# Input normalisation and the query, key, value product as one stage

### Which function is being tuned?

```python
def run_trunk(x, meta_tokens, ln_in_g, ln_in_b, params):
    ...
    h = layer_norm(jnp.concatenate([meta, x], axis=1), ln_in_g, ln_in_b)
    ...
def encoder_layer(x, lp, cos, sin):
    proj = x @ lp['w_in']                                   # 1024 -> 1664 + 768 columns
    y_rwkv = rwkv7_bidir(proj[..., :RWKV_IN_WIDTH], ...)
    y_attn = axial_gqa(proj[..., RWKV_IN_WIDTH:Q_END], proj[..., Q_END:AK_END], proj[..., AK_END:], ...)
    mix = jnp.concatenate([y_rwkv, y_attn], axis=-1) @ lp['w_out']
    ...
def rms_heads(x, g):
    return x * lax.rsqrt(jnp.mean(x * x, axis=-1, keepdims=True) + QK_EPS) * g.astype(F32)

def axial_gqa(pq, pk, pv, q_gain, k_gain, cos, sin):
    q = apply_axial_rope(rms_heads(_heads(pq.astype(F32)), q_gain), cos, sin)
    k = apply_axial_rope(rms_heads(_heads(pk.astype(F32)), k_gain), cos, sin)
    ...
```

### What does the change do?

One stage `front` in place of `project` and `qkv`.

The function `front` replaces `project` and `qkv` and runs ahead of `columns`. The operations on a tile keep their shapes and engines. In a slot t each engine works on several tiles: TensorE transposes tile t and multiplies tile t-1, while the norm and rotation belong to tile t-2 and the input normalisation to tiles t+1 and t+2. Loops are unrolled. The first three weight slots lie in `w_in` and the two output buffers.

```diff
+def front(nc, d, hT):
+    W_SLOTS = 3
...
+        raw = [w_in[:, :], out[:, 0, :], out[:, 1, :]]
...
+        def slots(step):
+            for t in range(-2, LAST + 3):
+                step(t)
...
             def _(sp):
+                def load_w(k):
+                    wait(sp, w_lo_done, k + 1 - W_SLOTS)
+                    sp.dma_start(raw[k % W_SLOTS], d["w_in"][k * P:(k + 1) * P, RWKV_IN:IN_WIDTH]).then_inc(w_loaded[k % W_SLOTS], 16)
+
+                load(0)
+                load(1)
+                for to, of in ((ln_g[:, :], d["ln_in_g"].partition_broadcast(P)), (ln_b[:, :], d["ln_in_b"].partition_broadcast(P)),
+                               (ident[:, :], d["ident"])):
+                    sp.dma_start(to, of).then_inc(ln_loaded, 16)
+                for k in range(W_SLOTS):
+                    load_w(k)
+                load(2)
+                for k in range(W_SLOTS, KT):
+                    load_w(k)
...
+                def step(t):
+                    if 0 <= t < NT:
+                        sp.wait_ge(hn_done, t + 1)
+                        sp.dma_start(d["h"][t * P:(t + 1) * P, :], hn[:, t % 2, :]).then_inc(h_stored[t % 2], 16)
+                    if is_tile(t + 3) and t >= 0:
+                        load(t + 3)
+                    if is_tile(t - 2):
+                        sp.wait_ge(out_done, t - 1)
+                        sp.dma_start(d["qkv"][(t - 2) * P:(t - 1) * P, :], out[:, t % 2, :]).then_inc(stored[t % 2], 16)
...
             def _(pool):
+                def step(t):
+                    if is_tile(t - 2):
+                        qk_root(t - 2)
+                    if t < 0 and is_tile(t + 2):
+                        root(t + 2)
+                    if is_tile(t + 1):
+                        shift(t + 1)
+                    if t >= 0 and is_tile(t + 2):
+                        root(t + 2)
+                    if is_tile(t - 2):
+                        swap(t - 2)
...
             def _(act):
+                def step(t):
+                    if is_tile(t - 2):
+                        squares(t - 2)
                     if is_tile(t + 1):
+                        normalise(t + 1)
+                    if t == -1:
+                        for k in range(2):
+                            split(k)
+                    if t == 0:
+                        split(2)
+                        split(3)
                     if is_tile(t):
+                        round_off(t)
+                    if t == 0:
+                        for k in range(4, KT):
+                            split(k)
...
             def _(dve):
+                def step(t):
+                    if is_tile(t - 2):
+                        sums(t - 2)
                     if is_tile(t + 2):
+                        stat(t + 2)
                     if is_tile(t + 1):
+                        scale(t + 1)
+                    if t == 0:
+                        split(2)
+                        split(3)
                     if is_tile(t):
+                        rest(t)
+                    if is_tile(t - 2):
+                        norm_heads(t - 2)
+                    if is_tile(t + 2):
+                        centre(t + 2)
+                    if t == -1:
+                        split(0)
+                        split(1)
+                    if t == 0:
+                        for k in range(4, KT):
+                            split(k)
+                    if is_tile(t - 2):
+                        rotate(t - 2)
...
             def _(pe):
+                def product(t):
+                    q, cols = t % 2, slice(t * P, (t + 1) * P)
+                    pe.wait_ge(lo_done, 2 * (t + 1))
+                    wait(pe, qk_done, t - 1)
+                    wait(pe, v_done, t - 1)
+                    for k in range(KT):
+                        if t == 0:
+                            pe.wait_ge(w_lo_done, k + 1)
+                        for j, (x, w) in enumerate(((h_hi, w_hi), (h_hi, w_lo), (h_lo, w_hi))):
+                            for c, width in ((0, 512), (1, 256)):
+                                last = nc.tensor.matmul(mm[:, q, c, 0:width], x[:, k, cols], w[:, k, c * 512:c * 512 + width],
+                                                        start=(k == 0 and j == 0), stop=(k == KT - 1 and j == 2))
+                    last.then_inc(product_done, 1)
+
+                def step(t):
+                    if is_tile(t):
+                        turn(t)
+                    if is_tile(t - 1):
+                        product(t - 1)
...
-        project(nc, d, (h_hi, h_lo))
+        front(nc, d, (h_hi, h_lo))
         if upto >= 2:
             columns(nc, d, (h_hi, h_lo))
-        if upto >= 3:
-            qkv(nc, d, (h_hi, h_lo))
```

More of the change, by code:

```diff
@@ L108, in alloc @@
     return sb, ps, sem
-def project(nc, d, hT):
+def front(nc, d, hT):
     h_hi, h_lo = hT
+    NQK = 640
+    W_SLOTS = 3
+    LAST = NT
     with ExitStack() as ctx:
         sb, ps, sem = alloc(ctx, nc)
[L117 to L154, removed]
@@ new lines, in front @@
+        ident = sb("fr_ident", [P, P])
+        ln_g = sb("fr_ln_g", [P, D])
+        ln_b = sb("fr_ln_b", [P, D])
+        neg_half = sb("fr_neg_half", [P, 10])
+        x_in = sb("fr_x", [P, 2, D])
+        hn = sb("fr_hn", [P, 2, D])
+        stats = sb("fr_stats", [P, 2, 12])
+        mv = sb("fr_mv", [P, 2, 2])
+        rstd = sb("fr_rstd", [P, 2, 1])
+        nmr = sb("fr_nmr", [P, 2, 1])
+        w_in = sb("fr_w", [P, QKV])
+        w_hi = sb("fr_w_hi", [P, KT, QKV], F32R)
+        w_lo = sb("fr_w_lo", [P, KT, QKV], F32R)
@@ new lines, in front @@
+        cos = sb("fr_cos", [P, NT + 1, HEAD])
+        sin = sb("fr_sin", [P, NT + 1, HEAD])
+        gain = sb("fr_gain", [P, 2, HEAD])
+        square = sb("fr_square", [P, NQK])
+        ssq = sb("fr_ssq", [P, 2, 10])
+        qk_rstd = sb("fr_qk_rstd", [P, 2, 10])
+        qk = sb("fr_qk", [P, 2, NQK])
+        turned = sb("fr_turned", [P, 2, NQK])
+        out = sb("fr_out", [P, 2, QKV])
+        tp = ps("fr_tp", [P, 4, 512])
+        mm = ps("fr_mm", [P, 2, 2, 512])
+        raw = [w_in[:, :], out[:, 0, :], out[:, 1, :]]
@@ new lines, in front @@
+        half_made = sem("fr_half_made")
+        x_loaded = [sem("fr_x0"), sem("fr_x1")]
+        ln_loaded = sem("fr_ln")
+        qk_loaded = sem("fr_qk_const")
+        w_loaded = [sem(f"fr_w{k}") for k in range(W_SLOTS)]
+        w_hi_done = sem("fr_w_hi_done")
+        w_lo_done = sem("fr_w_lo_done")
+        stats_done = sem("fr_stats_done")
+        rstd_done = sem("fr_rstd_done")
+        nmr_done = sem("fr_nmr_done")
+        normed = sem("fr_normed")
+        gained = sem("fr_gained")
@@ new lines, in front @@
+        hn_done = sem("fr_hn_done")
+        tp_done = sem("fr_tp_done")
+        hi_done = sem("fr_hi_done")
+        lo_done = sem("fr_lo_done")
+        h_stored = [sem("fr_h_stored0"), sem("fr_h_stored1")]
+        product_done = sem("fr_product_done")
+        squared = sem("fr_squared")
+        ssq_done = sem("fr_ssq_done")
+        qk_rstd_done = sem("fr_qk_rstd_done")
+        qk_done = sem("fr_qk_done")
+        swap_done = sem("fr_swap_done")
+        v_done = sem("fr_v_done")
+        out_done = sem("fr_out_done")
@@ L156, in is_tile @@
+        stored = [sem("fr_stored0"), sem("fr_stored1")]
+        vec = sem("fr_vec")
         def is_tile(t):
-            return not isinstance(t, int) or 0 <= t <= NT
+            return 0 <= t <= LAST
+        def slots(step):
+            for t in range(-2, LAST + 3):
+                step(t)
         with nc.Block() as block:
@@ L161, in _, with load @@
             def _(sp):
[L162 to L166, removed]
+                def load(t):
                     wait(sp, normed, t - 1)
-                    sp.dma_start(x_in[:, q, :], d["x"][bass.ds(t * P, P), :]).then_inc(x_loaded[q], 16)
@@ L171, in store @@
[L171 to L183, removed]
@@ L184, in _ @@
-                sp.wait_ge(h_stored[0], 16 * (NT // 2))
-                sp.wait_ge(h_stored[1], 16 * (NT // 2))
+                    sp.dma_start(x_in[:, t % 2, :], d["x"][t * P:(t + 1) * P, :]).then_inc(x_loaded[t % 2], 16)
+                def load_w(k):
[3 more added lines that the diff above has]
+                load(1)
@@ new lines, in _ @@
+                for to, of in ((ln_g[:, :], d["ln_in_g"].partition_broadcast(P)), (ln_b[:, :], d["ln_in_b"].partition_broadcast(P)),
[6 more added lines that the diff above has]
+                    load_w(k)
+                for to, of in ((cos[:, :, :], d["cos"].rearrange("t p c -> p t c")), (sin[:, :, :], d["sin"].rearrange("t p c -> p t c")),
+                               (gain[:, 0, :], d["q_gain"].partition_broadcast(P)), (gain[:, 1, :], d["k_gain"].partition_broadcast(P))):
+                    sp.dma_start(to, of).then_inc(qk_loaded, 16)
@@ L187, in _ @@
+                slots(step)
+                for q in range(2):
+                    sp.wait_ge(h_stored[q], 16 * (NT // 2))
```

(144 more changed lines are left out.)

152 lines of the change are left out of this document (removed).

### What did one profiled run look like?

How to read it: one execution, slowest core, us unless ns; L and a number is a source line. 1 busy time by engine, 2 the same in 40 slices (tenths; PEclk the granted TensorE clock), 3 DMA queues, 4 the chain that set the end, 5 groups by cost and what they waited for, 6 DMA issues and landing times. The chain is left out here.

```text
span 2911.3 us, 56500 instructions
## 1 busy us (share of the span) xinstructions
PE 2616.4 (90%) x23399; PEld 2247.8 (77%) x23399; DVE 1397.7 (48%) x2263; ACT 804.9 (28%) x1412; POOL 984.7 (34%) x604
## 2 busy tenths in 40 slices
PE   2499969599996899999995997999999999999996
PEld 1388858455553799999983777999999989999996
DVE  4235435456554676676764973223232462323235
ACT  2212111234443344444432122121112222112221
POOL 3215305435665122222213763223232242323221
PEclk9999989779998799999996998999999999999998
DMA  4222231200001133222203422222222223222211
GB/s 143 79 74 67 89 90 44 73 13 21 15 8 43 50 86 87 59 59 70 59 25 128 136 93 74 73 58 72 58 66 63 58 62 97 72 58 60 66 32 43
DMA packets 207353, 190.88 MB, mean 66 GB/s; under 512 B 16598, under 2 KB 174294, under 8 KB 207162
## 3 DMA queue, kind: packets, MB, share of 16 engines
q1 hardware_dynamic: 207162, 188.09, 21.5%
HBM read 147.16 MB, written 40.89 MB: 65 GB/s over the span
## 5 line engine op out<-in xcount | busy, mean ns | idle before, releaser
L2428 POOL TENSOR_TENSOR ff_w_lo<-w_raw,ff_w_hi 128x1024 fp32r<-128x1024 f32 x132 | 320.4, 2449 | 719.4 <-ACT ff_w_hi L2483 528.0
L2699 PE MATMUL ff_gu<-ff_x_hi,ff_w_hi 128*128 128x384 f32 x1408 | 472.8, 336 | 5.2 <-DVE ff_x_lo L2572 5.2
L2699 PE MATMUL ff_gu<-ff_x_hi,ff_w_lo 128*128 128x384 f32 x1408 | 472.5, 336 | 0.0
L2699 PE MATMUL ff_gu<-ff_x_lo,ff_w_hi 128*128 128x384 f32 x1408 | 472.4, 336 | 0.0
L2581 DVE SCALAR_TENSOR_TENSOR ff_th<-ff_th,ff_gu 128x384 f32<-128x384 f32 x88 | 48.8, 554 | 556.1 <-ACT ff_th L2495 556.1
L2699 PEld LDWEIGHTS ff_gu<-ff_x_hi,ff_w_hi 128*128 128x128 f32 x1408 | 265.7, 189 | 6.5 <-DVE ff_x_lo L2572 5.7
L2699 PEld LDWEIGHTS ff_gu<-ff_x_hi,ff_w_lo 128*128 128x128 f32 x1408 | 265.6, 189 | 0.8
L2699 PEld LDWEIGHTS ff_gu<-ff_x_lo,ff_w_hi 128*128 128x128 f32 x1408 | 265.7, 189 | 0.0
L2594 DVE TENSOR_TENSOR x<-ff_dn,x 128x512 f32<-128x512 f32 x264 | 178.9, 689 | 119.3 <-PE ff_dn L2710 119.2
L2710 PE MATMUL ff_dn<-ff_w_hi,ff_a_hi 128*128 128x512 f32 x528 | 207.0, 392 | 7.1 <-DVE x L2594 7.1
L2710 PE MATMUL ff_dn<-ff_w_hi,ff_a_lo 128*128 128x512 f32 x528 | 206.6, 391 | 0.0
(11 more groups left out here) (278 smaller groups left out, 5301.7 us busy)
## 6 DMA issues: line engine op xcount, KB each, us to landing
w_raw<-in_w_ffn_in SPq DMA_DIRECT2D x88, 512.0 KB, 5.0
w_raw<-in_w_ffn_out SPq DMA_DIRECT2D x44, 512.0 KB, 3.7
sc_x<-scratch_chT SPq DMA_DIRECT2D x72, 256.0 KB, 3.3
pj_x<-in_x SPq DMA_DIRECT2D x13, 512.0 KB, 3.7
co_w<-in_w_in SPq DMA_DIRECT2D x13, 512.0 KB, 5.7
scratch_chT<-co_sh SPq DMA_DIRECT2D x8, 785.0 KB, 4.3
scratch_scan<-sc_out SPq DMA_DIRECT2D x24, 260.0 KB, 2.7
mo_sc<-scratch_scan SPq DMA_DIRECT2D x24, 260.0 KB, 3.0
```

Of the source, the lines that this page charges most:

```text
L2428: nc.gpsimd.tensor_tensor(w_lo[:, q, x, :], w[:, q, x, :], w_hi[:, q, x, :].bitcast(F32), ALU.subtract).then_inc(done, 1)
L2699: last = nc.tensor.matmul(gu[:, g, m, 0:GRP], ww[:, q, m, k * P:(k + 1) * P], xx[:, k, g * GRP:(g + 1) * GRP], start=(j == 0), stop=(j == ...
```

### How fast was the old version?

| | before |
|---|---|
| median of three runs | 2906.27 us (2904.5 to 2912.08) |
| profiled execution, its own time / span | 2913.12 us / 2911.3 us |
| mean granted TensorE clock | 0.954 |
| busy share PE / DVE / POOL / ACT | 90% / 48% / 34% / 28% |
| MB moved over 16 DMA engines | 190.88, mean 66 GB/s |

### What did the forecast say?

It took a chain across engines to bound the first old stage and TensorE the product stage, 246.8 us together. Merged: 45 us, 12 slots of 11, then 12, so 189 to 190; less 2 for clock, 55 saved: 2851 us, range 2836 to 2878.

### Did it help?

Change in run time: -2.4%.

| | before | after |
|---|---|---|
| median of four runs each | 2905.39 us | 2836.06 us (2831.53 to 2839.97) |
| ratio, 95% interval | | 0.9756 (0.9742 to 0.9769) |
| profiled execution, its own time / span | 2913.12 / 2911.3 us | 2833.34 / 2831.6 us |
| first stage(s) ahead of the channel stage | 110.8 us | 175.1 us |
| channel stage | 301.2 us | 300.0 us |

The kernel is 69.3 us faster by the medians. The borders in the timeline show where: start, duration (us), engine, line, operation, idle.

The account below looks back on a forecast made before the run.

Parts of the forecast that it names:

- The mechanism and the direction: In the merged front stage, normalisation goes under the product and weight load and split under the fill; 0.9 chance of faster.
- The fill: Start of the front stage: the first product ends at about 45 us, as x, constants and 3 MB of weights share the queue.
- The slots: Front stage after the first product: 12 more slots of 11 us each, reaching 177 us.
- What a full slot is made of: Per tile: TensorE 8.7 us product plus 2.0 transposes; DVE about 4.2 normalisation, 4.5 heads, 1.6 waiting; estimate 11 us.
- The end: End of the front stage: the last tile's norm, rotation and store take 12 us more, as in the old stage.
- The colder clock: Start of the channel stage: 2 us taken off the saving for a colder TensorE clock.
- The strongest way to slower: Front stage: waits across engines don't overlap, slot about 20 us, stage some 300 us, kernel 2956 us; slower given 0.05.

### Why was the prediction too cautious?

The main cause of the outcome is the overlap of one tile's normalisation with another's product: with each product moved behind the whole normalisation, and all else of the new stage kept, the stage took 226.0 us instead of 175.1. So 50.9 of the 71.7 us by which the stage beats the two old ones (246.8 us) need the overlap. The other 20.8 us are left without it: 6.9 us of a quicker normalisation and 16.0 us of the old weight load and split at the head of the product stage, less 2.1 us behind. The parts don't simply add: with the overlap kept and the weights loaded and split ahead of everything else, only 4.9 us were lost.

The mechanism and the direction were forecast rightly: normalisation under the product, weights under the fill, and a slot near 11 us in which VectorE and TensorE are nearly level. The forecast was a stage of 189 to 190 us, 55 us saved and 2851 us for the kernel, with 2836 as the low end; it became 175.1 us, 69.3 us saved by the medians and 2836.06 us, at the very edge (0.9756 of the 2906.27 us that the forecast started from is 2835.4, just under it). The sizes were off, term by term:

- **The fill, the step that failed most.** It said that "the first product ends at about 45 us, since x, constants and 3 MB of weights share the queue at the start". It ended at 33.1 us, 11.9 us earlier. The forecast gives no rate. The old first stage moved 138 GB/s in its first 20 us, but it had two buffers for x and little else to load, and its loads waited for buffers. With weights to load as well, the same 20 us moved 233 GB/s; the product began at 23.6 us, while weights were still arriving, and the last weight block was split by 29.7 us.
- **The slots.** A slot is the time from one tile's product to the next. Twelve were forecast at 11 us, 132 us in all, and took 160.9 - 33.1 = 127.8 us, 4.2 less. That the sum came so near is partly luck, since the first gap was not forecast. From the first to the second product it is 19.3 us: the first stores of h were issued only at 29.3 us, behind the weight loads in the same queue, the third tile's normalisation waited for one, and TensorE stood idle for 7.0 us; then it began the second product at 0.84 us for two matmuls, where it later took 0.51, with a granted clock of 0.63 (33 to 43 us). A full slot, with one tile's normalisation beside another's product and the norm of a third, takes 10.44 us. Some are shorter: between the second and the sixth product they are 9.2 to 9.8 us, near TensorE's own time, until TensorE has caught up with VectorE, whose tiles are 10.44 us apart from the second on; and the last, with no normalisation left, takes 8.3.
- **What a full slot is made of.** TensorE's share was put at 10.6 us at most and is 9.2 to 9.4: the 8.7 us for the product were read over a stretch that includes the old stage's start, and the last product, alone in its slot, takes 8.3; eight transposes take 1.09 us among products where they took 1.96 in the old stage. VectorE was put at 8.7 us of work (the 4.5 us of it for the heads include the eight weight splits, 7.7 us in the same stretch) and 1.6 of waiting; in a full slot it works 9.4 us, small gaps included, and waits 1.1. But adding up one engine was not the right sum. The full slot is set by the loop through VectorE and GpSimd: the rotation's last addition, the sums, statistics and gain on VectorE, then the bias, the root and the swap on GpSimd, and the next addition, one behind the other in 10.44 us. Two runs showed it: with a third of the product left out on TensorE the slot stayed at 10.4 us; with 1.27 us of VectorE's work left out that is not on the loop, it fell only by the 0.46 us by which GpSimd's root became shorter, to 9.98.
- **The end.** 12 us were forecast from the last product to the next stage, as in the old one (535.55 to 547.93 us in its trace), and it took 14.2, 2.2 more: VectorE began the last tile's sums 2.5 us after its product, since it was still at work on the tile before; in the old stage it began them 0.9 us after. Over the three terms -11.9 - 4.2 + 2.2 = -13.9 us, which takes the forecast's 45 + 132 + 12 = 189 us to 175.1.
- **The colder clock.** 2 us were taken off for it in the channel stage. The granted clock did read lower there: 1.00 while TensorE worked densely (150 to 161 us), 0.59 in the 25 us in which it then idled, and 0.82 in its first 9 us of work in the channel stage; before, it read 1.00 all through (107 to 131 us). But the first matmuls took 0.63 us each (the very first 0.77) in both kernels, and the stage took 300.0 us against 301.2. The price was not seen.

The strongest way to slower, a slot of about 20 us because waits across engines don't overlap, did not come: VectorE waits 1.1 us in a full slot.

### What carries over to other kernels?

These two stages, which each left a different engine idle, gained most from running side by side: 50.9 of 71.7 us came from that and, with it in place, only 4.9 from hiding a load. Work out the slot by following the loop through the engines' own order, not by adding up one engine: taking 1.27 us of work off VectorE gave back 0.46, and only because an operation of GpSimd that is on the loop ran undisturbed; taking a third of the product off TensorE gave less than 0.1. A transfer rate read where loads waited for buffers (138 GB/s here) was a floor, not the rate of a stage with more to load (233 GB/s).

### What had not been expected of the hardware

- VectorE and GpSimd held each other up, and in the pairs that follow the operation that began second was held. VectorE's multiplication by the head gain (128x512) took 0.69 us alone, and 0.99 in a full slot, where it began while GpSimd's bias was running; for the last tile that was normalised it began 0.98 us into the bias and took 1.94. GpSimd's root took 1.00 us where it began during that multiplication, and 0.54 where the multiplication was left out. The 128x1 product after the root took 0.83 us beside the swap, and 0.16 in the variant without overlap, where the swap does not run beside it. The rotation's multiplication by the cosine took 0.81 us, as long as the addition of the same size that runs after the swap (0.82); but it began just ahead of the swap's second half, and that took 1.53 us where the first half took 0.87:

```profile
92.59 0.81 DVE L385 TENSOR_TENSOR fr_out<-fr_qk,fr_cos 128x640 f32<-128x640 f32 x1
92.61 1.53 POOL L251 TENSOR_TENSOR fr_turned<-fr_qk,fr_sin 128x320 f32<-128x320 f32 x1
...
140.65 2.38 POOL L235 TENSOR_TENSOR fr_hn<-fr_hn,fr_ln_b 128x1024 f32<-128x1024 f32 x1
141.63 1.94 DVE L377 TENSOR_TENSOR fr_qk<-fr_qk,fr_gain 128x512 f32<-128x512 f32 x1
```

On the loop that sets the slot this is 0.46 us for the root, which a run showed by leaving the multiplication out, and an estimated 0.66 for the swap's second half (1.53 less 0.87), which no run tested. In the fill, two of the eight weight splits on VectorE took 2.66 and 3.10 us beside the bias, where the others took about 0.95. Not every pair was held: the multiplication by the normalisation's gain began in each full slot while GpSimd's root for the ten heads was running, and took 1.22 us, as in the old stage. The Trainium skill, "GPSIMD Engine Reference", section 8 "Key points", says that GpSimd shares its SBUF interfaces with VectorE and contends with VectorE instructions that have two SBUF inputs; the trace agrees for all these pairs but the last, whose VectorE operation has two SBUF inputs too.

- The eight transposes of a tile take 1.97 us where TensorE otherwise idles and 1.09 us between products, while the column of the granted clock reads 1.00, the 2.4 GHz level, for both stretches (40 to 100 us of the variant without overlap; 54 to 106 us of the kernel after). In the kernel before, the channel stage's first ten matmuls of one size took 0.63 us or more and later ones 0.40, again with the column at 1.00 (122 to 131 us). That column alone does not show what sparse TensorE work costs.
